# Gate rows of a hybrid decoder step: four k tiles on the four 32-column groups of the array, from the raw history in fp32

## The chip, the cores and the metric

One Trainium2 chip, a program on all 8 cores, each with its own part of the prompt. The metric is the device time in microseconds of the slowest core.

## The reference

One step of a one-layer decoder trunk for a prompt of 1,024 tokens and 8 samples of 8 tokens, width 1,024: four gated branches (HGRN2, mLSTM, short convolution, Conformer convolution), merged, then a squared-ReLU MLP. The change concerns two small columns of the input projection, the input and forget gates of the mLSTM branch, four heads each:

```python
h = x * rsqrt(mean(x * x) + EPS) * norm_mix
proj = h @ w_in                      # igb, fgb: 4 columns each
i_pre = igb + i_bias
log_fb = log_sigmoid(fgb + f_bias)
```

They are wanted for every token of the prompt, as they set the decay and the stabiliser of the recurrence.

## The kernel before, in words

Each core owns 128 prompt tokens and 8 tokens of one sample (T = 136 columns). The states before its tokens it works out itself: the history of 896 earlier tokens (padded) lies transposed in SBUF, 8 k tiles of 128 features by 896 columns, and is handled in two halves of 448 columns (HF). Weights come in units of 1 MB (256 columns of a weight matrix) through four slots; SP loads a unit when the one that had the slot is done.

`plan` (line 107) writes out one list of items, and every engine goes through that list in order (TensorE from line 575, ScalarE from 900, VectorE from 1389). So the place of an item in the list is its place in each engine's queue. Products that end in an evacuation are jobs, which take four PSUM banks in turn; the side products (norms, transposes) use banks 6 and 7.

History products need more than one pass, as fp32r is not exact enough: ScalarE makes `xh_hi`, the history times the gain, rounded to fp32r, and its square (line 929 to 932, item `hist_part`); VectorE makes the rest `xh_lo` and adds up the squares (line 1410 to 1416). `xh_lo` lies over the raw history `xh_raw`, tile by tile. The item `hist_norm` sums the squares over the partitions with a ones matrix (line 594), and VectorE and ScalarE make 1/rms of it (`h_rstd`, lines 1402 to 1404 and 922). `fa_hist` multiplies four 128-column blocks of the forget weights, split into `w_hi` and `w_lo` (item `split`, ScalarE line 958, VectorE line 1430), with each half in 24 fp32r products (lines 527 to 529); VectorE scales the result (line 1445) and ScalarE makes the gate of it (lines 983 and 986).

The gate rows: POOL spreads the 8 columns of the gate weights `wif8` to 64 (lines 1064 to 1068), the item `rows_w` splits them into fp32r parts, `wif2`, and `rows_hist` multiplies a half with them:

```python
pe.matmul(bank(JOB[it])[:, 0:HF], wif2[:, k, :], xh_hi[:, k, c], start=k == 0, stop=False)
mm = pe.matmul(bank(JOB[it])[:, 0:HF], wif2[:, k, :], xh_lo[:, k, c], start=False,
               stop=k == KT - 1)
```

16 products for a half; ScalarE copies both parts out of PSUM (`r_if` and `hk`, lines 940 and 941). `rows_own` does the same for the core's own tokens with 8 fp32 products (line 609). `rows_half` adds, scales and biases the rows on VectorE (line 1226), then ScalarE copies the forget rows to partition 0 (lines 963 and 965). `rows_calc` takes them from there.

The list around the change, before: units gd, ad, cc, xc with the parts of half 0 between them, `rows_w`, unit fa 0, `split 0`, unit fa 1, `hist_norm 0`, two parts of half 1, `rows_hist 0`, `rows_own`, six parts, `rows_half 0`, `fa_hist (0,0)`, `fa_hist (1,0)`, `hist_norm 1`, `rows_hist 1`, `rows_half 1`, `fa_hist (2,0)`.

Of the kernel before, what the change touches and what calls it, by code (L numbers as in the profile page):

```python
# [24 lines left out]
P = 128  # L25
# [13 lines left out]
RW = 36  # L39
# [22 lines left out]
_n = 0  # L62
for _name, _w in (("norm_mix", KT), ("norm_mlp", KT), ("norm_final", KT), ("lb_logits", FT), ("norm_hgrn", FT),
                  ("norm_mlstm", FT), ("conv_conformer_b", FT), ("ln_conformer_g", FT), ("ln_conformer_b", FT),
                  ("conv_short_w", FT * CC), ("conv_conformer_w", FT * CD)):
    PAR[_name] = _n
    _n += _w
NPAR = _n
# [38 lines left out]
def plan():  # L107
# [9 lines left out]
    for name, p, n in (("gd", 0, 0), ("ad", 0, 0), ("gd", 1, 0), ("ad", 1, 2), ("cc", 0, 0), ("xc", 0, 2),  # L117
                       ("cc", 1, 2), ("xc", 1, 2)):
        unit(name, p)
        if (name, p) == ("gd", 0):  # L120
            items.append(("own_norm",))
        if (name, p) == ("ad", 1):
            items.append(("lower_bounds",))
        items += parts[0:n]
        parts = parts[n:]
    items.append(("rows_w",))
    unit("fa", 0)
    items.append(("split", 0))
    unit("fa", 1)
    taps = [("taps", n) for n in range(CD // 2 + 1)]  # L130
    parts = [("hist_part", 1, k) for k in range(KT)]
    items += [("hist_norm", 0)] + parts[0:2] + [("rows_hist", 0), ("rows_own",)] + parts[2:8] + [("rows_half", 0)]
    items += [("fa_hist", 0, 0), ("fa_hist", 1, 0), ("hist_norm", 1), ("rows_hist", 1), ("rows_half", 1)]
    items += [("fa_hist", 2, 0), ("fa_hist", 3, 0)]
    for b in range(FT):
        items.append(("fa_hist", b, 1))
# [103 lines left out]
def build(nc, a, o):  # L240
    with ExitStack() as top:
# [35 lines left out]
        ident = con[:, C_ID:C_ID + P]  # L277
        negm = con[:, C_NEG:C_NEG + P]
        neg_s = con[0:HS, C_NS:C_NS + HS]
        head_of = con[0:HS, C_HM:C_HM + H].rearrange("p (h o) -> p h o", o=1)  # L280
        m0 = rowc[:, C_M0:C_M0 + 1]


        with ExitStack() as st:
            w_hi = sb(st, "w_hi", [P, KT, 512], F32R)
            w_lo = sb(st, "w_lo", [P, KT, 512], F32R)
            xh_hi = sb(st, "xh_hi", [P, KT, HIST], F32R)
            xh_lo = sb(st, "xh_lo", [P, KT, HIST], F32R)
            dec = sb(st, "dec", [P, H, HIST])
            hk = sb(st, "hk", [P, RT])  # L290
            hc = sb(st, "hc", [P, RT])
            vt = sb(st, "vt", [P, 2, 512])
            va = sb(st, "va", [P, 2, H, P + 2])
            kd = sb(st, "kd", [P, 2, 512])
            wif = sb(st, "wif", [P, KT, 64])
            wif2 = sb(st, "wif2", [P, KT, P], F32R)
            y_d = sb(st, "y_d", [P, FT, TX])
            bcs = sb(st, "bcs", [P, FT, T])
            rcol = sb(st, "rcol", [P, NH, H])
            edge = sb(st, "edge", [P, FT * (CD - 1) + FT * (CC - 1)])  # L300
            with ExitStack() as conv:
                sgd = sb(conv, "sgd", [P, 2, TX])
                ccs = sb(conv, "ccs", [P, 2, TC])
                ysh = sb(conv, "ysh", [P, FT, YC])
            h_rstd = sb(st, "h_rstd", [P, HIST])
# [189 lines left out]
        def _(pe):  # L495
# [79 lines left out]
            for it in ITEMS:  # L575
# [16 lines left out]
                elif kind == "hist_norm":  # L592
                    pe.wait_ge(sem("hist_added"), KT * (it[1] + 1))
                    side_done(it, pe.matmul(ps[:, 6, 0:HF], ones[:, :], dec[:, 2, it[1] * HF:(it[1] + 1) * HF],
                                            start=True, stop=True))
                elif kind == "rows_hist":
                    wait_bank(it)
                    wait_hist_lo(pe, it[1])
                    pe.wait_ge(sem("wif_split"), 1)
                    c = slice(it[1] * HF, (it[1] + 1) * HF)  # L600
                    for k in range(KT):
                        pe.matmul(bank(JOB[it])[:, 0:HF], wif2[:, k, :], xh_hi[:, k, c], start=k == 0, stop=False)  # L602
                        mm = pe.matmul(bank(JOB[it])[:, 0:HF], wif2[:, k, :], xh_lo[:, k, c], start=False,  # L603
                                       stop=k == KT - 1)
                    done(it, mm)
                elif kind == "rows_own":
                    wait_bank(it)
                    for k in range(KT):
                        mm = pe.matmul(bank(JOB[it])[0:64, 0:T], wif[:, k, :], ho[:, k, 0:T], start=k == 0,
                                       stop=k == KT - 1)  # L610
                    done(it, mm)
                elif kind == "rows_cols":
                    pe.wait_ge(sem("rows_act"), 2)
                    pe.wait_ge(sem("con_in"), 16)
# [204 lines left out]
        def _(act):  # L819
# [80 lines left out]
            for it in ITEMS:  # L900
# [22 lines left out]
                elif kind == "hist_part":  # L923
# [6 lines left out]
                    if k >= 2:  # L930
                        act.wait_ge(sem("hist_added"), KT * half + k - 1)
                    act.activation(dec[:, k % 2, c], xh_raw[:, k, c], ACT.Square).then_inc(sem("hist_sq"), 1)
                elif kind == "rows_w":
                    act.wait_ge(sem("wif_made"), 1)
                    copy(wif2[:, :, 0:64], wif[:, :, :]).then_inc(sem("wif_hi"), 1)
                elif kind == "rows_hist":
                    wait_job(act, it)
                    c = slice(it[1] * HF, (it[1] + 1) * HF)
                    src = bank(JOB[it])
                    copy(r_if[:, c], src[0:RW, 0:HF])  # L940
                    evac(it, copy(hk[0:RW, c], src[64:64 + RW, 0:HF]))
                elif kind == "rows_own":
                    wait_job(act, it)
                    evac(it, copy(r_if[:, HIST:RT], bank(JOB[it])[0:RW, 0:T]))
                elif kind == "split":
                    g = it[1]
                    if g == 0:

                        act.wait_ge(sem("h_own"), KT)
                        wait_job(act, ("unit", 1))  # L950
                        act.wait_ge(sem("wif_made"), 1)
                    else:
                        act.wait_ge(sem("job_done"), HIST_LAST[g - 1] + 1)
                    u0 = [u for u in HIST_UNITS if HIST_UNITS[u] == g][0]
# [106 lines left out]
        @block.gpsimd  # L1061
        def _(pool):

            pool.memset(wif[:, :, :], 0.0).then_inc(sem("wif_zero"), 1)
            pool.wait_ge(sem("wif_in"), 16)
            pool.wait_ge(sem("wif_zero"), 1)
            pool.tensor_copy(wif[:, :, 0:H], wif8[:, :, 0:H])
            pool.tensor_copy(wif[:, :, 32:32 + H], wif8[:, :, H:2 * H]).then_inc(sem("wif_made"), 1)
            pool.wait_ge(sem("edge_in"), 16)
            pool.tensor_copy(e_d[:, :, HALO + OWN:HALO + OWN + HALO],  # L1070
                             edge[:, 0:FT * HALO].rearrange("p (t n) -> p t n", t=FT)).then_inc(sem("edges"), 1)
            pool.tensor_copy(e_c[:, :, CC - 1 + OWN:2 * (CC - 1) + OWN],
                             edge[:, FT * HALO:].rearrange("p (t n) -> p t n", t=FT)).then_inc(sem("edges"), 1)

            pool.wait_ge(sem("rows_act"), 3)
            pool.memset(va[:, :, :, P:P + 1], 1.0).then_inc(sem("ones_col"), 1)
            wait_hist_over(pool)
            pool.memset(vbO[:, :, P:P + 1], 1.0).then_inc(sem("ones_col"), 1)
            pool.memset(vbS[:, P:P + 1], 1.0).then_inc(sem("ones_col"), 1)
            pool.memset(eps[:, :], EPS).then_inc(sem("eps_set"), 1)  # L1080

        @block.vector
        def _(dve):
# [142 lines left out]
            def rows_half(half):  # L1226
                c, w = slice(half * HF, (half + 1) * HF), slice(HIST, RT)
                bias = pad[:, HIST:HIST + 1]
                wait_evac(dve, ("rows_hist", half))
                if half == 0:  # L1230
                    wait_evac(dve, ("rows_own",))
                    dve.wait_ge(sem("rows_in"), 32)
                    ts(r_if[:, w], r_if[:, w], bias, None, ALU.add, ALU.bypass)
                link(tt(r_if[:, c], r_if[:, c], hk[0:RW, c], ALU.add))
                link(tt(r_if[:, c], r_if[:, c], h_rstd[0:RW, c], ALU.mult))
                stt(r_if[:, c], r_if[:, c], bias, pad[:, c], ALU.add, ALU.add).then_inc(sem("rows_added"), 1)

            def rows_calc(part):
# [150 lines left out]
            for it in ITEMS:  # L1389
# [15 lines left out]
                elif kind == "hist_part":  # L1405

                    _, half, k = it
                    n, c = KT * half + k, slice(half * HF, (half + 1) * HF)
                    dve.wait_ge(sem("hist_sq"), n + 1)
                    stt(xh_lo[:, k, c], xh_raw[:, k, c], pcol("norm_mix", k), xh_hi[:, k, c].bitcast(F32), ALU.mult,  # L1410
                        ALU.subtract).then_inc(sem("hist_lo"), 1)
                    if k == 0:
                        dve.tensor_copy(dec[:, 2, c], dec[:, 0, c]).then_inc(sem("hist_added"), 1)
                    else:
                        dve.wait_ge(sem("hist_added"), n)
                        tt(dec[:, 2, c], dec[:, 2, c], dec[:, k % 2, c], ALU.add).then_inc(sem("hist_added"), 1)
                elif kind == "rows_w":
                    dve.wait_ge(sem("wif_hi"), 1)
                    tt(wif2[:, :, 64:], wif[:, :, :], wif2[:, :, 0:64].bitcast(F32), ALU.subtract) \
                        .then_inc(sem("wif_split"), 1)  # L1420
                elif kind == "short":
                    short()
                elif kind == "split":
# [333 lines left out]
```

## Time and profile before

| | us |
|---|---|
| median of 3 runs | 559.07 (558.86 to 560.97) |
| the profiled execution | 558.88 |
| its span, slowest core (core 6) | 557.1 |
| span of the fastest core (core 1) | 553.5 |
| TensorE busy | 545.8 |
| VectorE, ScalarE busy | 232.0, 128.4 |

The span runs from the first to the last instruction on a core. Times in the views below count from its start. PE is TensorE's matmuls (an fp32 matmul stands in the profile as two records), PEld its weight loads, DVE VectorE, ACT ScalarE, SPq the DMA queue that SP feeds. Lines that begin with L are lines of the kernel. A line can be that of a helper: L1093 is every tensor_tensor, L1096 every scalar_tensor_tensor, L1099 every tensor_scalar of VectorE, and L829 every copy, L842 every square root of ScalarE.

### The profile page before, as it was taken

The page shows a single profiled execution, that of the slowest core. Times are in us where ns is not written, and L with a number is a line of the kernel's source. Part 1 is how long each engine was busy: PE and PEld are TensorE (multiplying, and loading weights), DVE is VectorE, ACT ScalarE, POOL GpSimd, SP SyncE. Part 2 cuts the span into 40 slices and gives each one's busy share as a digit, 9 for nine tenths or more (in the row PEclk, how much of TensorE's full clock was granted, in tenths as well). Part 3 has the DMA queues.
Part 4 walks back from the last instruction along what each step waited for, and adds up shares of the span by engine and source line. Part 5 has one row for each costly group of instructions (what it writes and reads, how often), then busy time and mean ns, then how long its engine had stood idle before and what let it go on. Part 6 is the DMA issues. An engine that isn't in the chain of part 4 may idle for free.

```text
span 557.1 us, 9077 instructions; the slowest of 8 cores (553.5 to 557.1 us)
## 1 busy us (share of the span) xinstructions
PE 545.8 (98%) x3916; PEld 514.1 (92%) x3916; DVE 232.0 (42%) x537; ACT 128.4 (23%) x229; POOL 1.8 (0%) x13
## 2 busy tenths in 40 slices
PE   7998999999999999999999999999999999999995
PEld 7998989998889889888999999999999999999995
DVE  2347964988887716100432412453652410000024
ACT  2237858731012114101211010142000100000001
POOL 0000000000000000000000000000000000000000
PEclk8999999999999999999999999999999999999999
DMA  8999800170001300400799866474799888889831
GB/s 220 295 316 310 273 1 0 37 266 2 0 1 42 110 1 0 152 0 1 196 329 344 315 225 223 152 246 181 251 275 318 288 295 286 284 272 293 237 38 40
DMA packets 19815, 99.08 MB, mean 178 GB/s; under 512 B 1940, under 2 KB 7452, under 8 KB 8896
## 3 DMA queue, kind: packets, MB, share of 16 engines
q1 hardware_dynamic: 19056, 96.41, 53.6%
q10 hardware_dynamic: 720, 2.10, 1.3%
q8 instruction: 31, 0.51, 0.4%
q14 instruction: 8, 0.07, 0.0%
HBM read 96.20 MB, written 2.30 MB: 177 GB/s over the span
## 4 chain that ended last, share of the span: by engine, by line
PE 92%; DMA 6%; DVE 0%; ACT 0%; issue 0%; DVEq 0%
PE ps L521 37%; PE ps L527 9%; PE ps L529 9%; PE ps L528 9%; PE ps L801 8%; DMA w_raw<-in_wts 6%; PE ps L779 5%; PE ps L814 3%; PE ps L679 1%; PE ps L541 1%; PE ps L666 1%; PE ps L654 1%; PE ps L730 1%; PE ps L602 1%; PE ps L603 1%; PE ps L646 1%
## 5 line engine op out<-in xcount | busy, mean ns | idle before, releaser
L521 PE MATMUL ps<-ho,w_raw 128*128 128x136 f32 (+2 forms) x896 | 109.8, 281 | 2.3 <-DMA w_raw<-in_wts 2.3
L521 PEld LDWEIGHTS ps<-ho,w_raw 128*128 128x128 f32 x896 | 107.2, 189 | 4.2 <-DMA w_raw<-in_wts 2.8
L527 PE MATMUL ps<-w_hi,xh_hi 128*128 128x512 f32 x168 | 66.9, 398 | 0.0
L529 PE MATMUL ps<-w_hi,xh_lo 128*128 128x512 f32 x168 | 65.5, 390 | 0.0
L528 PE MATMUL ps<-w_lo,xh_hi 128*128 128x512 f32 x168 | 65.5, 390 | 0.0
L521 PE MATMUL ps<-ho,w_more 128*128 128x136 f32 x384 | 47.1, 280 | 0.0
L521 PEld LDWEIGHTS ps<-ho,w_more 128*128 128x128 f32 x384 | 45.3, 189 | 1.3 <-issue 1.1
L1093 DVE TENSOR_TENSOR u_t<-ps,ur 128x272 f32<-128x272 f32 x16 | 7.1, 442 | 88.0 <-ACT ur L892 88.0
L529 PEld LDWEIGHTS ps<-w_hi,xh_lo 128*128 128x128 f32 x168 | 31.5, 188 | 6.7
L528 PEld LDWEIGHTS ps<-w_lo,xh_hi 128*128 128x128 f32 x168 | 31.6, 188 | 6.1
L527 PEld LDWEIGHTS ps<-w_hi,xh_hi 128*128 128x128 f32 x168 | 31.6, 188 | 6.0
L1096 DVE SCALAR_TENSOR_TENSOR y_d<-e_d,par,y_d 128x166 f32<-128x166 f32 x120 | 36.9, 384 | 0.0
L521 PE MATMUL ps<-sq,w_more 128*128 128x136 f32 x256 | 31.0, 279 | 0.0
L521 PEld LDWEIGHTS ps<-sq,w_more 128*128 128x128 f32 x256 | 30.2, 190 | 0.0
L892 ACT ACTIVATE ur<-ps 128x272 f32<-128x272 f32 x16 | 6.4, 398 | 93.1 <-PE ps L521 93.1
L801 PE MATMUL ps<-u_t,w_more 128*128 128x136 f32 x224 | 27.1, 279 | 0.0
L801 PEld LDWEIGHTS ps<-u_t,w_more 128*128 128x128 f32 x224 | 26.5, 190 | 0.0
L527 PE MATMUL ps<-xh_hi,w_hi 128*128 128x448 f32 x64 | 23.5, 367 | 0.0
L528 PE MATMUL ps<-xh_lo,w_hi 128*128 128x448 f32 x64 | 23.4, 365 | 0.0
L529 PE MATMUL ps<-xh_hi,w_lo 128*128 128x448 f32 x64 | 23.4, 365 | 0.0
L1093 DVE TENSOR_TENSOR w_lo<-w_raw,w_hi 128x512 fp32r<-128x512 f32 x32 | 19.6, 683 | 0.5 <-ACT w_hi L829 0.5
L521 PE MATMUL ps<-sq,w_raw 128*128 128x136 f32 x160 | 19.3, 279 | 0.0
(339 smaller groups left out, 714.6 us busy)
## 6 DMA issues: line engine op xcount, KB each, us to landing
w_raw<-in_wts SPq DMA_DIRECT2D x48, 1024.0 KB, 7.2
w_more<-in_wts SPq DMA_DIRECT2D x36, 1024.0 KB, 6.6
xh_raw<-in_x_hist SPq DMA_DIRECT2D x4, 896.0 KB, 14.8
w_raw<-in_wts ACTq DMA_DIRECT2D x4, 256.0 KB, 9.6
w_raw<-in_wts ACTq DMA_DIRECT2D x1, 1024.0 KB, 10.7
xo<-in_x_own SPq DMA_DIRECT2D x2, 334.0 KB, 8.4
x<-in_x_own SPq DMA_DIRECT2D x1, 544.0 KB, 10.0
out_y<-x SPq DMA_DIRECT2D x2, 204.0 KB
```

The costliest lines, as they stand in the source:

```text
L521: mm = pe.matmul(bank(JOB[it])[:, x * n:(x + 1) * n], w[:, k, x * P:(x + 1) * P], src[:, k, 0:n], start=k == 0, stop=k == nk - 1)
L527: pe.matmul(out, lh, rh, start=first, stop=False)
L528: pe.matmul(out, lh, rl, start=False, stop=False)
L529: return pe.matmul(out, ll, rh, start=False, stop=last)
L541: mm = pe.matmul(bank(JOB[it])[:, x * TX:(x + 1) * TX], w[:, k, x * P:(x + 1) * P], xg[:, k, :], start=k == 0 and x == 0, stop=k == KT - 1 ...
L602: pe.matmul(bank(JOB[it])[:, 0:HF], wif2[:, k, :], xh_hi[:, k, c], start=k == 0, stop=False)
L779: mm = pe.matmul(bank(JOB[it])[:, x * T:(x + 1) * T], w[:, k, c:c + P], src[:, k, :], start=k == 0, stop=k == FT - 1)
L801: mm = pe.matmul(total(n), w[:, k, n * P:(n + 1) * P], u_t[:, 2 * i + k, :], start=i == 0 and k == 0 and n < 3, stop=False, skip_group_che ...
L814: mm = pe.matmul(total(n), w[:, k, n % 2 * P:(n % 2 + 1) * P], u_t[:, 24 + k, :], start=False, stop=k == KT - 1, skip_group_check=True)
L892: act.activation(ur[:, p % 2, :, :], src, ACT.Relu).then_inc(sem("relu"), 1)
L1093: return dve.tensor_tensor(out, x, y, op)
L1096: return dve.scalar_tensor_tensor(out, x, sc, y, op0, op1)
```

## The change

The gate rows of the history are computed in fp32 from the raw history, before `xh_lo` is laid over it, with the gain in the weights. The weights are 32 columns wide, so a product takes one of the four 32-column groups of the array. Four k tiles go to the four groups, into the four quarters of a PSUM bank, and the second four are added to them (item `rows_part`, half and part). The own rows are done in the same way (`rows_part_own`). ScalarE copies the four partial sums of each row out (`rows_take`), and `rows_hist` and `rows_own` become one fp32 product each, with a 0/1 matrix `row_of` that adds the four and puts the rows on partitions 0 and 32. The split of the gate weights (`rows_w`, `wif2`) is gone, and with it an addition of VectorE and a copy of ScalarE for each half.

The order changes as well: the new items stand where the first lines of the diff put them, VectorE's parts of the history wait for the `rows_part` that reads the tile which they overwrite, and `rows_hist` waits for `rows_take`.

```diff
-                  ("conv_short_w", FT * CC), ("conv_conformer_w", FT * CD)):
+                  ("conv_short_w", FT * CC), ("conv_conformer_w", FT * CD), ("row_of", RW)):
...
+        if (name, p) == ("cc", 0):
+            items.append(("rows_part", 0, 0))
         items += parts[0:n]
         parts = parts[n:]
-    items.append(("rows_w",))
+    items += [("rows_part", 0, 1), ("rows_part_own",), ("rows_take", 0)]
     unit("fa", 0)
-    items.append(("split", 0))
+    items += [("rows_own",), ("split", 0)]
     unit("fa", 1)
     taps = [("taps", n) for n in range(CD // 2 + 1)]
     parts = [("hist_part", 1, k) for k in range(KT)]
-    items += [("hist_norm", 0)] + parts[0:2] + [("rows_hist", 0), ("rows_own",)] + parts[2:8] + [("rows_half", 0)]
-    items += [("fa_hist", 0, 0), ("fa_hist", 1, 0), ("hist_norm", 1), ("rows_hist", 1), ("rows_half", 1)]
+    items += [("rows_part", 1, 0), ("hist_norm", 0)] + parts[0:2] + [("rows_hist", 0)] + parts[2:8]
+    items += [("rows_half", 0), ("fa_hist", 0, 0), ("rows_part", 1, 1), ("rows_take", 1), ("fa_hist", 1, 0), ("hist_norm", 1), ("rows_hist", 1), ("rows_half", 1)]
     items += [("fa_hist", 2, 0), ("fa_hist", 3, 0)]
...
+                elif kind == "rows_part":
+
+                    _, half, part = it
+                    pe.wait_ge(sem("wif_made"), 2)
+                    pe.wait_ge(sem(f"xh_in{half}{part}"), 16)
+                    c = slice(half * HF, (half + 1) * HF)
+                    for j in range(4):
+                        k = 4 * part + j
+                        mm = pe.matmul(ps[32 * j:32 * j + 32, 4 + half, 0:HF], wif[:, 1, k, :], xh_raw[:, k, c],
+                                       start=part == 0, stop=part == 1)
+                    mm.then_inc(sem("rows_part"), 1)
+                elif kind == "rows_part_own":
+                    for k in range(KT):
+                        j = k % 4
+                        mm = pe.matmul(ps[32 * j:32 * j + 32, 7, 0:T], wif[:, 0, k, :], ho[:, k, 0:T], start=k < 4,
+                                       stop=k >= 4)
+                    mm.then_inc(sem("rows_part_own"), 1)
                 elif kind == "rows_hist":
+
                     wait_bank(it)
-                    wait_hist_lo(pe, it[1])
-                    pe.wait_ge(sem("wif_split"), 1)
+                    pe.wait_ge(sem("rows_parts_in"), it[1] + 2)
                     c = slice(it[1] * HF, (it[1] + 1) * HF)
-                    for k in range(KT):
-                        pe.matmul(bank(JOB[it])[:, 0:HF], wif2[:, k, :], xh_hi[:, k, c], start=k == 0, stop=False)
-                        mm = pe.matmul(bank(JOB[it])[:, 0:HF], wif2[:, k, :], xh_lo[:, k, c], start=False,
-                                       stop=k == KT - 1)
-                    done(it, mm)
+                    done(it, pe.matmul(bank(JOB[it])[0:RW, 0:HF], row_of, hk[:, c], start=True, stop=True))
                 elif kind == "rows_own":
                     wait_bank(it)
-                    for k in range(KT):
-                        mm = pe.matmul(bank(JOB[it])[0:64, 0:T], wif[:, k, :], ho[:, k, 0:T], start=k == 0,
-                                       stop=k == KT - 1)
-                    done(it, mm)
+                    pe.wait_ge(sem("rows_parts_in"), 1)
+                    done(it, pe.matmul(bank(JOB[it])[0:RW, 0:T], row_of, hk[:, HIST:RT], start=True, stop=True))
...
-                elif kind == "rows_w":
-                    act.wait_ge(sem("wif_made"), 1)
-                    copy(wif2[:, :, 0:64], wif[:, :, :]).then_inc(sem("wif_hi"), 1)
-                elif kind == "rows_hist":
-                    wait_job(act, it)
-                    c = slice(it[1] * HF, (it[1] + 1) * HF)
-                    src = bank(JOB[it])
-                    copy(r_if[:, c], src[0:RW, 0:HF])
-                    evac(it, copy(hk[0:RW, c], src[64:64 + RW, 0:HF]))
+                elif kind == "rows_take":
+                    half = it[1]
+                    if half == 0:
+                        act.wait_ge(sem("rows_part_own"), 1)
+                        copy(hk[:, HIST:RT], ps[:, 7, 0:T]).then_inc(sem("rows_parts_in"), 1)
+                    act.wait_ge(sem("rows_part"), 2 * half + 2)
+                    copy(hk[:, half * HF:(half + 1) * HF], ps[:, 4 + half, 0:HF]).then_inc(sem("rows_parts_in"), 1)
...
-            pool.tensor_copy(wif[:, :, 0:H], wif8[:, :, 0:H])
-            pool.tensor_copy(wif[:, :, 32:32 + H], wif8[:, :, H:2 * H]).then_inc(sem("wif_made"), 1)
+            pool.wait_ge(sem("par_in"), 16)
+            pool.tensor_copy(wif[:, 0, :, 0:2 * H], wif8[:, :, :]).then_inc(sem("wif_made"), 1)
+            gain = par[:, PAR["norm_mix"]:PAR["norm_mix"] + KT].rearrange("p (k o) -> p k o", o=1)
+            pool.tensor_tensor(wif[:, 1, :, 0:2 * H], wif8[:, :, :], gain.broadcast_to([P, KT, 2 * H]), ALU.mult) \
+                .then_inc(sem("wif_made"), 1)
...
-                wait_evac(dve, ("rows_hist", half))
+                wait_job(dve, ("rows_hist", half))
...
-                link(tt(r_if[:, c], r_if[:, c], hk[0:RW, c], ALU.add))
-                link(tt(r_if[:, c], r_if[:, c], h_rstd[0:RW, c], ALU.mult))
+                it = "rows_hist", half
+                evac(it, tt(r_if[:, c], bank(JOB[it])[0:RW, 0:HF], h_rstd[0:RW, c], ALU.mult))
+                wait_evac(dve, it)
                 stt(r_if[:, c], r_if[:, c], bias, pad[:, c], ALU.add, ALU.add).then_inc(sem("rows_added"), 1)
...
                     dve.wait_ge(sem("hist_sq"), n + 1)
+                    dve.wait_ge(sem("rows_part"), 2 * half + k // 4 + 1)
...
-                elif kind == "rows_w":
-                    dve.wait_ge(sem("wif_hi"), 1)
-                    tt(wif2[:, :, 64:], wif[:, :, :], wif2[:, :, 0:64].bitcast(F32), ALU.subtract) \
-                        .then_inc(sem("wif_split"), 1)
...
+    row_of = np.zeros((P, RW), np.float32)
+    for j in range(4):
+        for h in range(H):
+            row_of[32 * j + h, h] = row_of[32 * j + H + h, 32 + h] = 1.0
+    params.append(row_of)
```

## Rows read from the trace of the kernel before

**Rows 1.** The page: its head and its table of busy time by engine.

```profile
span 557.1 us, 9077 instructions; the slowest of 8 cores (553.5 to 557.1 us)
...
PE 545.8 (98%) x3916; PEld 514.1 (92%) x3916; DVE 232.0 (42%) x537; ACT 128.4 (23%) x229; POOL 1.8 (0%) x13
```

**Rows 2.** Waits of TensorE from 75 us on: us in total, times, longest.

```profile
PE ps L790 <- ACT sq L1055: 0.5, 1, 0.5
```

**Rows 3.** Timeline of TensorE's front: start, length, records, in brackets the pause before.

```profile
29.93 15.31 PE L521 MATMUL ps<-ho,w_raw 128*128 128x138 f32 x128 [0.53 <-DMA w_raw<-in_wts]
47.03 7.72 PE L521 MATMUL ps<-ho,w_raw 128*128 128x136 f32 x64 [1.80 <-DMA w_raw<-in_wts]
```

**Rows 4.** Chain of waits, 54 to 61.2 and 68.8 to 75.2 us: start, length, what.

```profile
54.75 0.75 PE ps L594 x2
...
58.76 2.00 PE ps L609 x16
60.76 0.40 PE ps L527
...
70.67 0.96 PE ps L594 x2
71.63 0.20 PE ps L602
...
74.89 0.20 PE ps L527
```

**Rows 5.** Timeline of VectorE, 52 to 73 us.

```profile
52.01 4.90 DVE L1093 TENSOR_TENSOR w_lo<-w_raw,w_hi 128x512 fp32r<-128x512 f32 x8
...
57.34 0.61 DVE L1099 TENSOR_SCALAR h_rstd<-ps 128x448 f32<-128x448 f32 x1
58.60 2.95 DVE L1404 RECIPROCAL h_rstd<-h_rstd 128x448 f32<-128x448 f32 x1 [0.65 <-ACT h_rstd L842]
...
69.89 0.61 DVE L1093 TENSOR_TENSOR dec<-dec 128x448 f32<-128x448 f32 x1
...
70.62 0.61 DVE L1093 TENSOR_TENSOR r_if<-r_if,hk 36x448 f32<-36x448 f32 x1
```

**Rows 6.** Timeline of ScalarE, 72 to 80 us.

```profile
72.63 0.78 ACT L829 ACTIVATE r_f<-r_if 4x136 f32<-4x136 f32 x2 [3.78 <-DVE r_if L1096]
73.43 1.28 ACT L983 ACT_TABLE_LOAD   x1
...
75.34 0.76 ACT L986 ACTIVATE dec<-dec,lbt 128x448 f32<-128x448 f32 x1
...
79.69 0.54 ACT L829 ACTIVATE hk<-ps 36x448 f32<-36x448 f32 x1
```

**Rows 7.** Timeline of SP's queue, 28 to 48 us, and engines' busy time 34 to 45 us.

```profile
33.98 4.09 SPq L437 DMA_DIRECT2D w_raw<-in_wts  x2
...
34.00:45.00 11.00, 11.00 (x96) 11.00 (x94) 3.10 (x8) 4.28 (x9) 0.00 (x0) 1.00 1.00 313
```

(The second row: stretch, us, then busy us of PE, PEld, DVE, ACT and POOL with instructions, granted clock, DMA share, GB/s.)

**Rows 8.** Timeline of POOL, 30 to 31 us.

```profile
30.42 0.21 POOL L1068 COPY wif<-wif 128x32 f32<-128x32 f32 x1
```

**Rows 9.** Clock: TensorE's timeline, and stretches as in rows 7. Core 6 first, then core 2.

```profile
9.10 6.45 PE L541 MATMUL ps<-xg,w_raw 128*128 128x166 f32 x32 [1.89 <-DMA w_raw<-in_wts]
15.68 4.68 PE L521 MATMUL ps<-xg,w_raw 128*128 128x166 f32 x32
...
551.17 0.50 PE L790 MATMUL ps<-sq,ones 128*128 128x136 f32 x2 [0.51 <-ACT sq L1055]
...
10.00:12.00 2.00, 2.00 (x9) 2.00 (x8) 1.51 (x5) 0.76 (x1) 0.00 (x0) 0.50 1.24 398
555.50:556.00 0.50, 0.00 (x0) 0.00 (x0) 0.00 (x0) 0.00 (x0) 0.00 (x0) 0.58 1.05 380
...
549.49 0.50 PE L790 MATMUL ps<-sq,ones 128*128 128x136 f32 x2 [0.51 <-ACT sq L1055]
...
552.50:553.00 0.50, 0.00 (x0) 0.00 (x0) 0.47 (x2) 0.00 (x0) 0.00 (x0) 0.68 0.00 0
```

More of the change, by code:

```diff
@@ L279, in build @@
         neg_s = con[0:HS, C_NS:C_NS + HS]
+        row_of = par[:, PAR["row_of"]:PAR["row_of"] + RW]
         head_of = con[0:HS, C_HM:C_HM + H].rearrange("p (h o) -> p h o", o=1)
@@ L294, in build @@
             kd = sb(st, "kd", [P, 2, 512])
-            wif = sb(st, "wif", [P, KT, 64])
-            wif2 = sb(st, "wif2", [P, KT, P], F32R)
+            wif = sb(st, "wif", [P, 2, KT, 32])
             y_d = sb(st, "y_d", [P, FT, TX])
@@ L950, in _ @@
                         wait_job(act, ("unit", 1))
-                        act.wait_ge(sem("wif_made"), 1)
+                        act.wait_ge(sem("wif_made"), 2)
                     else:
@@ L1062, in _ @@
         def _(pool):
-            pool.memset(wif[:, :, :], 0.0).then_inc(sem("wif_zero"), 1)
+            pool.memset(wif[:, :, :, :], 0.0).then_inc(sem("wif_zero"), 1)
             pool.wait_ge(sem("wif_in"), 16)
             pool.wait_ge(sem("wif_zero"), 1)
-            pool.tensor_copy(wif[:, :, 0:H], wif8[:, :, 0:H])
-            pool.tensor_copy(wif[:, :, 32:32 + H], wif8[:, :, H:2 * H]).then_inc(sem("wif_made"), 1)
+            pool.wait_ge(sem("par_in"), 16)
[3 more added lines that the diff above has]
+                .then_inc(sem("wif_made"), 1)
             pool.wait_ge(sem("edge_in"), 16)
```

## The prediction

> **What bounds the kernel now.** I read the page's engine table first: TensorE is busy for 545.8 of 557.1 us, VectorE and ScalarE for under half of it [rows 1]. The waits come next: from 75 us to the end TensorE waits once, for 0.5 us at the close [rows 2]. So a microsecond by which TensorE reaches, say, 75 us earlier or later arrives whole at the end. The timeline of the front shows the one pause that can absorb work: after cc and xc the engine is done at 29.93 + 15.31 = 45.24 us and starts fa at 47.03, when fa's weights land [rows 3]. The chain of waits around the rows gives the prices on TensorE [rows 4], and the timelines of VectorE and ScalarE show what feeds it at 70 us [rows 5, 6]: the last square is added at 69.89 + 0.61 = 70.50, and the history's second norm product starts at 70.67. There VectorE and TensorE arrive together, although no wait is listed. This is the place to watch.
>
> **What goes.** The first rows_hist runs from 54.75 + 0.75 = 55.50 to 58.76 and the second from 71.63 to 74.89: 3.26 us each. rows_own takes 2.00, and the fp32r product behind it 0.40, where one of these 448 columns takes 0.20. That is 2.20 us, of which about 0.28 is for going to narrower weights and back: 16 records at the 0.12 of fa's (7.72 over 64, rows 3) are 1.92. Together 8.72 us on TensorE [rows 3, 4]. ScalarE's and VectorE's weight split (rows_w) goes too; the partial-sum copies take its place.
>
> **What comes, on TensorE.** One fp32 product of 448 columns is two records in 0.75 us, so 0.375 each [rows 4]. A group of four k tiles costs 0.75 us if the four column groups run wholly side by side, and 8 x 0.375 = 3.0 if one after another. No row before shows two column groups at work, so these are the bounds. I take the case between. Each product is two records that need the same column group, and if records start in order, only the second record of one product and the first of the next can overlap: 5 x 0.375 = 1.88 us, 2.16 with 0.28 for the change of shape and back. The own part, eight products of 136 columns, is then 9 x 0.12 = 1.08 (bounds 0.45 and 1.92). The 0/1 products are 0.75 + 0.28 = 1.03 for a half and 0.24 + 0.28 = 0.52 for the own rows.
> The Trainium skill, TensorEngine Tiling (Array Packing), Key Properties, says that a change of tiling mode drains the engine; by it the 0.28 is paid at each change, as I count it, where the drain-free sum would be about 2 us lower. The 0.28 of rows_own agrees.
>
> **The sum up to the second norm.** cc ends as before. rows_part(0,0) lies behind it, so xc's and cc's second units end 2.16 later, at 47.40; rows_part(0,1) and the own part follow: 47.40 + 0.14 + 1.88 + 1.08 + 0.14 = 50.64 for the start of fa, 3.61 late, after the 1.80 us pause has been used up. fa (3.86 a unit), rows_own 0.52 and rows_part(1,0) 2.16 put the first norm product at 61.0 to 61.8 (before: 54.75). rows_hist saves 2.23, then fa_hist and rows_part(1,1) bring TensorE to the second norm product at 70.67 + 3.61 + 0.52 + 2.16 - 2.23 - 2.20 + 2.16 = 74.7.
> VectorE comes there just as late. Before, it took up the first norm at 57.34 and had added its last square at 70.50: 13.16 us of root, reciprocal and eight history parts [rows 5]. Now it takes it up at 61.85 and ends at 75.0. The added waits of a history part for rows_part don't show there: rows_part(1,1) is done at 69.85, and the fifth part begins at 70.6. In half 0 they hold parts 0 to 3 and behind them xc's product until 36.1, parts 4 to 7 from 49.4 to 54.5; what needs them next is the norm product at 61.0.
>
> **The new wait decides.** rows_hist(1) used to need only the split history. Now it needs rows_take(1), and on ScalarE this copy stands behind rows_half(0) and the gate of fa_hist(0,0), which wait for VectorE to finish all eight parts, the row sums and fa_hist's product. Before, from the last square at 70.50, ScalarE had turned the rows from 72.63, loaded a table for 1.28 and ended that gate at 75.34 + 0.76 = 76.10 [rows 5, 6]: 5.60 us. Minus 0.64 for the row addition that is gone (0.61 and its hand-over), plus 0.54 for the copy out of PSUM (price of the 36x448 one, rows 6; by the 0.76 of the dearest there 0.2 more), plus 0.1 to start the product: 5.6 us. Even if nothing upstream were late, rows_hist(1) could not begin before 76.1, after the 74.89 at which it was over before. In my case it begins at 75.0 + 5.6 = 80.6; the norm product ends at 75.75, so TensorE stands still for 4.8 us, with only fa_hist(2,0) and everything else queued behind it. fa_hist(2,0) starts at 80.6 + 1.03 = 81.6 instead of 74.89: **+6.7 us**.
>
> **The clock.** After the last matmul the granted clock falls to 0.5, the 1.2 GHz level: on core 2 the matmuls end at 549.99 and it falls at 552.68 (mean 0.68 of that half microsecond), on core 6 at 551.67 and 555.58 [rows 9]: after 2.7 and 3.9 us. A stop of 4.8 us should drop it on all cores. At the start of core 6, with 0.5 granted, 32 records of L541 take 6.45 us where 32 of the same shape take 4.68 [rows 9]: 1.8 us lost. The bounds are 0 and, twice that loss, 3.5; I take 2.0, close to the row. Sum: 6.7 + 2.0 = 8.7.
>
> **What costs nothing.** SP issues the second fa unit once xc is done, 2.16 later; behind it queue the history's second half, the rows and the constants. The loads of the first fa unit began at 33.98 and landed at 47.03 with the DMA engines at 1.00 of their time [rows 3, 7], so the queue has work until then and landings stay. If that cover were gone, the 2.16 would be paid. The 36 columns added to par are 18 KB of a front that moves 313 GB/s, under 0.1 us. POOL's two new weight copies replace two of 0.21 us that ended at 30.6 [rows 8], 3.3 us before cc's job is done and SP goes on at 33.98 [rows 7]; each may take double. DVE's sum out of PSUM keeps rows_hist(0)'s bank until rows_half(0); its next user is fa_hist(2,0), which waits for more already.
>
> **Against the time measured.** The profiled execution took 558.88 us with a span of 557.1; the median is 559.07, the same within 0.2. 558.9 + 8.7 = **567.6 us**, 1.5% slower. The measurement can tell about 0.5%, 2.8 us.
>
> **Rivals.**
> *Side by side* (0.25): a group costs 0.75. Then fa starts at 45.24 + 1.03 + 0.14 + 0.75 + 0.45 + 0.14 = 47.75, 0.7 late. The weight split behind it (4.90 us of VectorE, rows 5) is 0.7 late, plus 0.5 since ScalarE now clears rows_own before it. The first norm is taken up at 58.6, the last square added at 71.8, rows_hist(1) begins at 77.4 and fa_hist(2,0) at 78.4: +3.5, with the clock +5.5, 564.4 us; 562.4 without.
> The Trainium skill, TensorE: Matmul & The Clock Gate, Part 3 (packing small matmuls), says that matmuls on different tiles run concurrently, a pack lasting little longer than one; by it this rival's price is right. The same section says that matmuls start and end in program order, which speaks for my price. No run here shows either.
> *Not at once* (0.20): the groups run one after another, so the change doesn't do what it says. The group costs 3.28, fa starts at 53.7, the first norm product ends at 66.0, the fifth history part waits for rows_part(1,1) until 75.2, the last square comes at 79.7, fa_hist(2,0) at 86.3: +11.4, with the clock 13.4, 572.3 us.
> *Faster* (0.05): the copy rows_take(1) is served before TensorE gets to rows_hist(1). That decides; then with side-by-side groups TensorE's ledger alone counts: 0.7 + 0.52 + 2 x 1.03 + 2 x 1.03 - 8.72 = -3.4, 555.5 us. For it: TensorE does get less work. Against it: ScalarE's order, and VectorE's 13.16 us, which the change doesn't shorten.
> My case has 0.45. The last 0.05 is side by side with a chain a microsecond shorter and no clock loss, within 0.5%.
>
> **Numbers.** The range 562.4 to 572.5 runs from side by side without a clock loss to one after another, and leaves out about 0.15. Faster 0.05, same 0.06, slower 0.89.
>
> **What would show it.** The starts of the four products of a rows_part: within 0.1 us of one another (side by side), 0.38 apart (mine) or 0.75 apart (one after another). fa's start near 50.6. In the waits, TensorE at the 0/1 product for ScalarE's hk copy, 4 to 5 us, and a granted clock under 1 behind it. The prediction is wrong if that wait is under 1 us, or if TensorE later makes up time.

## The result, and the profile after

The changed kernel takes 564.47 us (median of 4 executions, 564.34 to 566.27), the kernel before, run beside it, 559.28. The ratio is 1.009, with an interval of 1.0068 to 1.0113: slower by about 5 us. The profiled execution is the 566.27 one, 1.8 above the median. In some executions of the kernels below, and in all ten of e3 and e6, two to four cores ran for 100 us and more at a granted clock of about 0.8, for a reason that no run here shows: the times given are medians of the executions without that, and for e3 and e6 the spans of the cores without it.

The page of the changed kernel: head, busy time by engine, granted clock in 40 slices.

```profile
span 564.5 us, 9106 instructions; the slowest of 8 cores (561.3 to 564.5 us)
...
PE 546.5 (97%) x3922; PEld 508.9 (90%) x3922; DVE 230.6 (41%) x534; ACT 127.2 (23%) x227; POOL 2.0 (0%) x13
...
PEclk8999969999999999999999999999999999999999
```

TensorE is busy for 0.7 us more than before [rows 1], although the change takes work away from it. One reason is the granted clock: one slice, from 70.6 to 84.7 us, now has 6 tenths. The span grew by 7.4 us, so the other 6.7 is standing still. The waits of TensorE in the changed kernel (us in total, times, longest):

```profile
PE ps L620 <- ACT hk L842: 4.4, 1, 4.4
PE ps L543 <- DVE xg L1113: 2.6, 1, 2.6
PE ps L596 <- DVE dec L1107: 2.4, 1, 2.4
PE ps L523 <- DMA w_raw<-in_wts: 1.2, 1, 1.2
```

Before there was none between 75 us and the close [rows 2]. The first line is the wait that was forecast: the 0/1 product (L620) for ScalarE's copy of the partial sums. The third is a second one just ahead of it: the norm product (L596) for VectorE's last square. TensorE's timeline shows both, and the gate rows in their new form:

```profile
30.75 4.03 PE L523 MATMUL ps<-ho,w_raw 128*128 128x138 f32 x32 [1.19 <-DMA w_raw<-in_wts]
34.70 0.96 PE L606 MATMUL ps<-xh_raw,wif 128*32 128x448 f32 x8
...
47.07 0.96 PE L606 MATMUL ps<-xh_raw,wif 128*32 128x448 f32 x8
47.85 0.65 PE L612 MATMUL ps<-ho,wif 128*32 128x136 f32 x16
48.42 3.97 PE L523 MATMUL ps<-ho,w_raw 128*128 128x136 f32 x32
...
56.59 0.96 PE L606 MATMUL ps<-xh_raw,wif 128*32 128x448 f32 x8
57.47 1.02 PE L596 MATMUL ps<-dec,ones 128*128 128x448 f32 x2
58.42 0.94 PE L620 MATMUL ps<-hk,par 128*36 128x448 f32 x2
...
72.81 0.99 PE L596 MATMUL ps<-dec,ones 128*128 128x448 f32 x2 [2.43 <-DVE dec L1107]
...
78.17 1.68 PE L620 MATMUL ps<-hk,par 128*36 128x448 f32 x2 [4.38 <-ACT hk L842]
79.78 0.74 PE L529 MATMUL ps<-xh_hi,w_hi 128*128 128x448 f32 x1
80.32 0.57 PE L530 MATMUL ps<-xh_lo,w_hi 128*128 128x448 f32 x1
...
84.48 0.36 PE L530 MATMUL ps<-xh_lo,w_hi 128*128 128x448 f32 x1
```

The length of a row runs past the start of the next one, since matmuls overlap: what an item costs is read from start to start. A group of four k tiles (L606) takes 47.85 - 47.07 = 0.78 us with the own part, of the same shape, behind it, and 57.47 - 56.59 = 0.88 with 128-column weights behind it. Counted like this, a part of what a change of shape costs falls on the neighbours: at the first group, the last wide record ahead of it starts at 34.50 and the second wide one behind it at 35.82, 1.32 us apart, where two such records follow each other in 0.24. So a group between wide matmuls costs TensorE 1.08 us in all; the forecast had 2.16. The own part takes 0.57 from start to start (forecast 1.08, and 0.14 for the change of shape behind it), a 0/1 product 0.87 (1.03, with both changes). TensorE comes to the second norm product at 72.81 - 2.43 = 70.38 and waits there, then waits again, and fa_hist(2,0) starts at 79.78 where it was 74.89 [rows 4]: 4.89 late. Behind it the records are 0.57 us long up to 84 us and 0.36 from then on: the same work at half the clock. Core 6 in two stretches (us, busy PE, PEld, DVE, ACT, POOL, granted clock, DMA share, GB/s):

```profile
82.00:84.00 2.00, 2.00 (x7) 1.78 (x6) 2.00 (x1) 0.00 (x0) 0.00 (x0) 0.50 0.00 0
84.00:90.00 6.00, 6.00 (x31) 5.52 (x31) 2.08 (x4) 3.20 (x4) 0.00 (x0) 0.99 0.00 0
```

The level is 1.2 GHz until 84 and 2.4 GHz behind it. The clock fell in this place on all eight cores. Last, the two engines that feed the waits, VectorE and ScalarE, in their timelines:

```profile
48.17 0.69 DVE L1110 SCALAR_TENSOR_TENSOR xh_lo<-xh_raw,par,xh_hi 128x448 fp32r<-128x448 f32 x1 [5.67 <-PE ps L606]
...
54.16 4.91 DVE L1107 TENSOR_TENSOR w_lo<-w_raw,w_hi 128x512 fp32r<-128x512 f32 x8
...
59.51 0.62 DVE L1113 TENSOR_SCALAR h_rstd<-ps 128x448 f32<-128x448 f32 x1
...
72.05 0.62 DVE L1107 TENSOR_TENSOR dec<-dec 128x448 f32<-128x448 f32 x1
```

```profile
51.75 1.28 ACT L882 ACT_TABLE_LOAD   x1
53.05 0.40 ACT L882 ACTIVATE fA<-ps 128x272 f32<-128x272 f32 x1
53.34 0.26 ACT L842 ACTIVATE r_if<-ps 36x136 f32<-36x136 f32 x1
53.50 4.27 ACT L842 ACTIVATE w_hi<-w_raw 128x512 fp32r<-128x512 f32 x8
...
74.14 0.78 ACT L842 ACTIVATE r_f<-r_if 4x136 f32<-4x136 f32 x2 [3.13 <-DVE r_if L1110]
74.94 1.28 ACT L994 ACT_TABLE_LOAD   x1
...
76.84 0.76 ACT L997 ACTIVATE dec<-dec,lbt 128x448 f32<-128x448 f32 x1
77.51 0.52 ACT L842 ACTIVATE hk<-ps 128x448 f32<-128x448 f32 x1
```

The weight split, the first norm and the last square (72.67) are each 2.15 to 2.17 later than before [rows 5]: VectorE carries one delay through, it gets no slower. On ScalarE the copy of the partial sums stands last, behind the rows, a table load and the gate, and ends at 78.03; TensorE goes on at 78.17.

### The profile page after: what moved, and what is told of

The parts are those of the page before. It is cut to its first block, busy times and chain, and to the rows that moved or that the text cites. A ratio compares the mean times of both kernels' runs of the same rounds, so it can differ in the third digit from the quotient of the medians.

```text
span 564.5 us, 9106 instructions; the slowest of 8 cores (561.3 to 564.5 us)
## 1 busy us (share of the span) xinstructions
PE 546.5 (97%) x3922; PEld 508.9 (90%) x3922; DVE 230.6 (41%) x534; ACT 127.2 (23%) x227; POOL 2.0 (0%) x13
## 4 chain that ended last, share of the span: by engine, by line
PE 89%; DMA 4%; DVE 3%; ACT 2%; issue 1%; DVEq 0%; ACTq 0%
PE ps L523 37%; PE ps L529 9%; PE ps L530 9%; PE ps L531 9%; PE ps L814 8%; PE ps L792 5%; DMA w_raw<-in_wts 3%; PE ps L827 3%; DMA xo<-in_x_own 1%; PE ps L692 1%; PE ps L679 1%; PE ps L667 1%; PE ps L543 1%; DVE dec L1107 1%; DVE w_lo L1107 1%
```

## The experiments

The theory after this reading: the four column groups do run side by side, so TensorE's work got shorter; the loss is the two stops between 70 and 78 us, made by the place of the items in the queues, and the half clock behind them. The rivals: the gate rows themselves are dear, or the clock costs nothing.

**e1_take_early.** The copies of the second half's partial sums are taken ahead of the rows and the gate, so that ScalarE gets to them in time.

```diff
-    items += [("rows_half", 0), ("fa_hist", 0, 0), ("rows_part", 1, 1), ("rows_take", 1), ("fa_hist", 1, 0), ("hist_norm", 1), ...]
+    items += [("rows_take", 1), ("rows_half", 0), ("fa_hist", 0, 0), ("rows_part", 1, 1), ("fa_hist", 1, 0), ("hist_norm", 1), ...]
```

> The changed kernel with one edit: on ScalarE the copy rows_take(1) stands ahead of rows_half(0) and the gate of fa_hist(0,0) instead of behind them. Theory A (the copy's place in ScalarE's queue holds TensorE up, and the clock falls because of that stop): TensorE's wait at the 0/1 product of half 1 falls from 4.4 us to under 0.5, the wait for the last square stays at about 2.4, fa_hist(2,0) starts near 74.7 us on core 6, the granted clock stays at 1 or nearly, and the time is 559 us (557.5 to 560.5), level with the kernel before. Theory B (the loss is the history chain of VectorE, which is 2 us late because its parts wait for rows_part): the place of the copy matters little, the wait moves to another semaphore of the same chain, 563 to 564.5 us.

Measured: 560.42 us, ratio to the kernel before (561.06 on this chip) 0.9985 (0.9964 to 1.0006). The wait at the 0/1 product is gone, the one at the norm product is still there. The slowest core's timeline:

```profile
72.40 1.39 PE L596 MATMUL ps<-dec,ones 128*128 128x448 f32 x2 [2.42 <-DVE dec L1107]
73.72 1.71 PE L620 MATMUL ps<-hk,par 128*36 128x448 f32 x2
```

So the order on ScalarE was the cause of the 4.4 us, and its removal alone brings the kernel level with before. The expectation that the clock would stay did not hold: the rows 1.39 and 1.71 us long, where 0.9 is usual, show the half clock behind a stop of 2.4 us, and this core was at 0.50 from 73 to 76 us. On cores 1, 5 and 6 it did not fall, although they stood still for as long, and there the two rows have their usual length (0.99 and 0.94 on core 6): it is the clock, not the stop, that makes the rows long. From the start of the first norm product to the end of the last matmul these three cores take 494.1 to 494.2 us, the other five 495.7 to 496.4.

**e2_norm_later.** e1, and fa_hist(2,0) ahead of the second norm product, so that TensorE has work while VectorE finishes its squares.

```diff
-    ... ("fa_hist", 1, 0), ("hist_norm", 1), ("rows_hist", 1), ("rows_half", 1)]
-    items += [("fa_hist", 2, 0), ("fa_hist", 3, 0)]
+    ... ("fa_hist", 1, 0), ("fa_hist", 2, 0)]
+    items += [("hist_norm", 1), ("rows_hist", 1), ("rows_half", 1), ("fa_hist", 3, 0)]
```

> As the run before, and fa_hist(2,0) stands ahead of the second norm product on all engines, so that TensorE has 4.9 us of work while VectorE ends its squares. Theory A: no wait of TensorE over 0.5 us between 50 us and the end, the saving of the matmuls (3.4 us in the prediction's ledger with column groups side by side) arrives at the end: 556 us (555 to 557), faster than before. Theory B: VectorE's lateness reappears as another wait, 558 us or more.

Measured: 556.13 us, ratio 0.9913 (0.988 to 0.9946): faster than both kernels. On the slowest core no wait of TensorE is left from 50 us to the last 0.5 us one. This is the rival *Faster* of the prediction, built.

**e3_one_group.** The changed kernel with all eight k tiles on column group 0 instead of four groups; the copies and the 0/1 products go over 32 partitions.

```diff
-                        mm = pe.matmul(ps[32 * j:32 * j + 32, 4 + half, 0:HF], wif[:, 1, k, :], xh_raw[:, k, c],
-                                       start=part == 0, stop=part == 1)
+                        mm = pe.matmul(ps[0:32, 4 + half, 0:HF], wif[:, 1, k, :], xh_raw[:, k, c], start=k == 0,
+                                       stop=k == KT - 1)
...
```

> The changed kernel with all eight k tiles of a half and of the own rows on the same column group (PSUM partitions 0 to 31), added up there; the copies take 32 partitions and the 0/1 product contracts over 32. Same number of records, same 32-column weights. If the four groups side by side are what makes a rows_part short: a rows_part takes 3.0 us instead of 0.8 and the own part 1.9 instead of 0.6, fa starts 5 us later than in the changed kernel, and the time is 572 us (570 to 574). If it is the narrow weights that make it short: a rows_part stays at 0.8 and the time at 564.5.

Measured: cores 0 to 3 had spans of 570.2 to 571.6 us in the profiled execution, where the changed kernel has 561.3 to 564.5. TensorE's timeline on core 2:

```profile
33.59 3.19 PE L606 MATMUL ps<-xh_raw,wif 128*32 128x448 f32 x8
...
51.22 2.02 PE L611 MATMUL ps<-ho,wif 128*32 128x136 f32 x16
```

The same eight records take 3.19 where four groups take 0.96, and the own part 2.02 where it took 0.65. The narrow weights alone shorten nothing: records on one column group follow one after another.

**e4_fill.** The changed kernel with 18 idle products on TensorE ahead of the wait for the copy, to hold the clock. Added work, none left out.

```diff
                     wait_bank(it)
+                    if it[1]:
+                        for _ in range(18):
+                            pe.matmul(ps[:, 7, 0:P], ones[:, :], ones[:, :], start=True, stop=True)
                     pe.wait_ge(sem("rows_parts_in"), it[1] + 2)
```

> The changed kernel with 18 more fp32 products of ones with ones (128 columns, about 3.9 us in all, into a bank that nobody reads) on TensorE between the second norm product and the wait for the copy. The wait for the copy ends when it did; only TensorE is busy in the meantime. Theory A with the clock as a cost of its own: the granted clock stays at 1 behind it, fa_hist(2,0) runs 0.20 us a record instead of 0.37, and the time is 562 us (561.5 to 562.8), 2 to 3 us under the changed kernel. If the slow records have another cause than the clock: 564.5 us.

Measured: 564.77 us, ratio 1.0066 (1.0044 to 1.0087), above the 562 expected, and no verdict on the clock. On seven of the eight cores it had already fallen around the 2.5 us stop ahead of the norm product, so the fill itself ran slowly. On the slowest core it ended at 79.9 us, after the copy, which was done at 78.6:

```profile
73.36 1.14 PE L596 MATMUL ps<-dec,ones 128*128 128x448 f32 x2 [2.52 <-DVE dec L1110]
74.30 5.70 PE L620 MATMUL ps<-ones 128*128 128x128 f32 x36
79.93 0.94 PE L623 MATMUL ps<-hk,par 128*36 128x448 f32 x2
```

**e5_fill_both.** The same with both stops filled: 9 products ahead of the norm product and 16 ahead of the 0/1 product.

```diff
                 elif kind == "hist_norm":
...
+                    if it[1]:
+                        for _ in range(9):
+                            pe.matmul(ps[:, 7, 0:P], ones[:, :], ones[:, :], start=True, stop=True)
                     pe.wait_ge(sem("hist_added"), KT * (it[1] + 1))
...
                     wait_bank(it)
+                    if it[1]:
+                        for _ in range(16):
+                            pe.matmul(ps[:, 7, 0:P], ones[:, :], ones[:, :], start=True, stop=True)
                     pe.wait_ge(sem("rows_parts_in"), it[1] + 2)
```

> The changed kernel with products of ones by ones (fp32, 128 columns, two records each, their result read by nothing) issued on TensorE in both stops of its second half: 9 of them ahead of the wait for the last square and 16 ahead of the wait for the copy of the partial sums, so that TensorE is busy in the 2.4 and the 4.4 us in which it stood still. No part of the computation is left out. Theory (part of what the stops cost is the granted clock that falls behind them): the granted clock stays at 1.00 from 60 to 90 us, the products of fa_hist stand 0.36 us apart at once and not 0.57 apart, and the time is 562 us (561 to 562.8), 2 to 3 under the 564.5 of the change. Rival (the clock costs nothing, only the stops do): 564.5 us, as the products fill only time in which the engine stood still anyway.

Measured: 563.89 us where the kernel before had 561.14, ratio 1.0056 (1.0026 to 1.0087). The time lies above the range expected; by the ratios it is 0.34% or 1.9 us under the changed kernel, but the intervals overlap. The rows decide. On no core did the granted clock leave 1.00 between 70 and 90 us, and the timeline of the slowest core shows what that does:

```profile
74.29 3.73 PE L623 MATMUL ps<-ones 128*128 128x128 f32 x32
78.80 0.94 PE L626 MATMUL ps<-hk,par 128*36 128x448 f32 x2 [0.78 <-ACT hk L848]
79.67 0.47 PE L529 MATMUL ps<-xh_hi,w_hi 128*128 128x448 f32 x1
79.98 0.36 PE L530 MATMUL ps<-xh_lo,w_hi 128*128 128x448 f32 x1
...
82.81 0.36 PE L529 MATMUL ps<-xh_hi,w_hi 128*128 128x448 f32 x1
```

32 records of the fill take 3.73 where 36 took 5.70 in e4. From the start of the 0/1 product to the start of the 16th record of fa_hist(2,0) it is 82.81 - 78.80 = 4.01 us, and 4.01 or 4.02 on every core. In the changed kernel the same stretch takes 5.48 to 6.83 us, 6.25 in the mean of the eight cores. So the half clock costs 1.5 to 2.8 us, 2.2 in the mean.

**e6_one_group_later.** e2's order with e3's one column group. The own part, as it stands in both:

```diff
-                        mm = pe.matmul(ps[32 * j:32 * j + 32, 7, 0:T], wif[:, 0, k, :], ho[:, k, 0:T], start=k < 4,
-                                       stop=k >= 4)
+                        mm = pe.matmul(ps[0:32, 7, 0:T], wif[:, 0, k, :], ho[:, k, 0:T], start=k == 0,
+                                       stop=k == KT - 1)
```

> The order of e2_norm_later, with all eight k tiles of a gate row on one column group (32 partitions, the copies and the 0/1 product over 32 partitions), so that the two differ in the column groups alone. Theory (the four groups run side by side, which makes a rows_part 0.9 us where one group takes 3.2, and the own part 0.65 where it takes 2.0): four times 2.25 and once 1.35 us more on TensorE, so 556.1 + 10.3, less the 1.8 us pause ahead of fa that takes part of it (e2 has used up some of it): 565 us (563.5 to 566.5). Rival (the groups are not what makes e2 fast, the order is): 556 to 558 us.

Measured: cores 0, 1, 4 and 5 had spans of 562.4 to 564.0 in the profiled execution (the ratio of 1.048 is that of the other four). e2's kernel, run again beside it as e8 (below), had 552.1 to 555.5, so the difference is 8.5 us between the slowest and 10.3 between the fastest: the theory, not the rival. Core 1's timeline:

```profile
47.39 3.19 PE L606 MATMUL ps<-xh_raw,wif 128*32 128x448 f32 x8
50.42 2.02 PE L611 MATMUL ps<-ho,wif 128*32 128x136 f32 x16
52.37 3.98 PE L523 MATMUL ps<-ho,w_raw 128*128 128x136 f32 x32
```

**e7_before_norm_later and e8_norm_later_again.** The control for e2: the kernel before with the later norm product, and e2's kernel once more, on the same chip.

```diff
-    items += [("fa_hist", 0, 0), ("fa_hist", 1, 0), ("hist_norm", 1), ("rows_hist", 1), ("rows_half", 1)]
-    items += [("fa_hist", 2, 0), ("fa_hist", 3, 0)]
+    items += [("fa_hist", 0, 0), ("fa_hist", 1, 0), ("fa_hist", 2, 0), ("hist_norm", 1), ("rows_hist", 1), ("rows_half", 1)]
+    items += [("fa_hist", 3, 0)]
```

> The kernel before, with one line of its order changed as in e2_norm_later: fa_hist(2,0) ahead of hist_norm(1), rows_hist(1) and rows_half(1). Theory (the kernel before has no wait to lose there, and what e2 gains comes from the shorter work on TensorE): level with the kernel before, within 0.3 us of it (the norm product took 0.96 us there as in the kernels without a wait). Rival (the order alone gives e2's gain, whatever the gate rows do): 4 to 5 us faster than the kernel before, as e2 is.

> The kernel of e2_norm_later once more, beside e7_before_norm_later, which has the same order and the gate rows of before. Theory: the ledger of TensorE, with products on four groups at the measured 0.9 and 0.65 us, makes it 3 to 5 us faster than e7: 555.5 to 556.5 where e7 is at 558.5 to 559.5. Rival (the order is all): the same time as e7 within 0.5 us.

Measured: e7 560.45 us, ratio to the kernel before 0.9986 (0.9963 to 1.0008); e8 556.82, ratio 0.9917 (0.9888 to 0.9945). The order alone brings nothing that can be measured; the gate rows on four groups, in that order, bring 0.9986 - 0.9917 = 0.7%, or 3.9 of 561 us (3.6 by the medians; by the two intervals, some 2 to 6). The traces are sharper for the part behind the front: from the start of the first norm product to the end of the last matmul, every core of e7 takes 496.9 us and every core of e8 491.4 to 491.5. So 5.4 us of work are gone there, and the rest is the dearer front. What the front costs differs by core, since the pause ahead of fa does: in e7 it is 0.2 us at most on cores 0, 3 and 4, and 2.81 us on core 1. On core 1 the clock fell there, too, and fa's 64 records took 9.35 us instead of 7.72 [rows 3]:

```profile
47.03 9.35 PE L521 MATMUL ps<-ho,w_raw 128*128 128x136 f32 x64 [2.81 <-DMA w_raw<-in_wts]
```

It is e7's slowest core (558.6 us), and core 2, with a pause of 2.37 and the same fall, the next (558.0); the others have 553.1 to 555.8. In e8 the added products fill the pause. So in these executions a part of e8's gain on the slowest core is this clock and not work. TensorE's timeline of e8 on its slowest core, where the two stops were:

```profile
76.08 0.91 PE L596 MATMUL ps<-dec,ones 128*128 128x448 f32 x2
76.92 0.94 PE L620 MATMUL ps<-hk,par 128*36 128x448 f32 x2
77.79 0.47 PE L529 MATMUL ps<-xh_hi,w_hi 128*128 128x448 f32 x1
```

No bracket stands behind a row: norm product, 0/1 product and history product follow without a pause, and all at the full clock.

## Why the prediction was right in sign and too high in size

**The price of a column group** is the step that failed: "5 x 0.375 = 1.88 us", 2.16 with the change of shape. Measured are 0.78, and 1.08 with it. I let only the second record of one product and the first of the next overlap. A window view of L606 in 50 ns stretches, changed kernel, core 6 (us, busy PE and PEld, clock, DMA share, GB/s; the x counts records at work):

```profile
34.65:34.70 0.05, 0.00 (x0) 0.00 (x0) 1.00 1.12 328
34.70:34.75 0.05, 0.04 (x4) 0.05 (x7) 1.00 1.16 492
...
35.05:35.10 0.05, 0.05 (x4) 0.00 (x0) 1.00 0.77 328
35.10:35.15 0.05, 0.05 (x8) 0.00 (x0) 1.00 0.73 164
```

Four records start together in the first stretch and four more about 0.4 us later. Records on one column group follow one after another (e3: eight in 3.19 us), so the four that start together stand on four groups: all four products have their first record at once and their second record at once; my chain of five steps does not exist, and the rival *Side by side*, which I gave 0.25, had the price (0.75, and 1.03 with the change of shape) and the time (564.4). The Trainium skill, TensorE: Matmul & The Clock Gate, Part 3, says that a pack on different tiles lasts little longer than one of its matmuls; the trace agrees, with 0.78 us beside 0.75 for one fp32 product [rows 4]. The same section says that matmuls start in program order, from which I had argued for my price. Nothing in the trace speaks against that order for the products; what failed is my step from products to records, that both records of a product must start before the next product's.

**What followed from it.** fa starts at 48.42, not 50.64, and 0.82 us of its 1.39 of delay is only that cc began at 30.75 on this core, later than the 29.93 of before [rows 3], behind its weights; that landing differs by core (on core 1 of the changed kernel cc begins at 29.20). The first norm product starts at 57.47 instead of 61.0 to 61.8, and TensorE is at the second one at 70.38, not 74.7. VectorE's last square is done at 72.67, not 75.0; that is 2.33 of the 2.55 us by which fa_hist(2,0) is less late at the full clock than forecast (4.15, below, for 6.7).

**What costs nothing** held but for one cover. I wrote that the history parts which wait for rows_part are needed next by the norm product at 61.0. ScalarE is reached first: VectorE's part waits 5.67 us for L606, ScalarE's squares wait for VectorE's sums, and the table load for fa's gate begins at 51.75. The copy of fa's first unit (fA) so begins at 53.05, 2.00 later than the 51.05 of before; 1.39 of that is fa's start, by the difference 0.61 is this queue. The split of fa's weights is behind it, with 0.16 more for the own rows' copy: 2.16, the delay that VectorE carries to its last square. The rival had 0.7 + 0.5 for this and put the last square at 71.8; it came at 72.67.

**VectorE's 13.16 us and the new wait** were right: 72.67 - 59.51 = 13.16, as before. From the last square to rows_hist(1) I had 5.6 us by the order of ScalarE's queue; it is 78.17 - 72.67 = 5.5. I gave the wait 4.8 us; it is 4.38. What I had not named is the stop of 2.43 us ahead of it: in my case both engines came to the norm product together, in the true one TensorE was shortened and VectorE was not. The two stops together, 6.81 us, replace my one of 4.8.

**The clock** fell, as said, and cost 2.2 us in the mean of the cores (2.0 forecast, bounds 0 to 3.5). But it did not take a stop of 4.8 us: on every core it fell within 1.1 us of the end of the norm product between the two stops, on core 6 at 73.8 us.

**The sum on core 6.** fa_hist(2,0) is 4.89 late. The half clock costs this core 6.72 - 4.01 = 2.71 from the 0/1 product on, of which 0.74 (1.68 for 0.94) is in the 4.89. Together 4.89 + 1.97 = 6.86, against 7.4 in the spans; 0.5 is not accounted for. That *Side by side* hit the median of 564.47 with its 564.4 is in part luck: it put fa_hist(2,0) 3.5 late at the full clock, and core 6 has 4.89 - 0.74 = 4.15. The typical gain and loss agree too: two stops and the clock are 6.81 + 2.2 = 9.0 us, and between the changed kernel and e8, which differ in the order of items alone, the median cores of the profiled executions differ by 562.0 - 553.1 = 8.9. For the work itself the rival *Faster* had 3.4 us less; e8 against e7 came out 3.6 to 3.9 less, a part of it the clock in e7's pause.

## What to carry to other kernels

When the four column groups are free, count a set of products on them as one product, but cost the queues of the engines behind it with the same care: work that TensorE is spared turns into a stop wherever it then waits for an engine that was not spared. A new wait on a copy is priced by what stands ahead of that copy in its engine's queue, and the cure is to move the copy up, then to put other matmuls in front of the product that waits. A stop can also cost the half clock behind it, and a few idle products in every stop show how much of the loss that is.

## What was not expected of the hardware

The two records of an fp32 product need not follow each other: products on other column groups had their first records in between (four records from 34.70, the next four 0.4 us later). A stop of 2.4 us dropped the granted clock on five of eight cores in e1, whereas the last matmuls of the kernel before were followed by 2.7 and 3.9 us at full clock [rows 9]; the length of the stop alone does not say whether the clock falls. A change from 128 to 32 columns and back costs about 0.33 us (1.08 less the 0.75 of one product), where I had counted 0.28; part of it shows in the records of the neighbours.
